# Issuing the store of a block's results from ScalarE instead of Pool, in a mixture-of-experts block

### What is the reference?

```python
def expert_block(args):
    xb, e = args                                   # 128 x 1024 rows of one expert
    gu = xb @ w_gate_up[e] + b_gate_up[e]
    gate, up = jnp.split(gu, 2, axis=-1)
    gate = jnp.minimum(gate, SWIGLU_LIMIT)
    up = jnp.clip(up, -SWIGLU_LIMIT, SWIGLU_LIMIT)
    act = (up + 1.0) * gate * jax.nn.sigmoid(SWIGLU_ALPHA * gate)
    return act @ w_down[e] + b_down[e]
ys = lax.map(expert_block, (xs, block_expert)).reshape(R, D)
out = jnp.zeros((T, D), h.dtype).at[row_tok].add(ys * row_gate[:, None])
```

### What does the change do?

The loop of ScalarE gets the store behind its copy, with a wait for the copy to be complete, and issues it on its own queue. Pool's `store` and the semaphore `ys_free` go; ScalarE waits on the store's own semaphore `yb_st` before it writes YS again, and the final gather's wait is raised by the 16 that Pool adds at the start.

```diff
@@ Pool @@
-            def store(i, back):
-                pl.wait_ge(yb_rd, i + (2 - back))
-                pl.dma_start(y_dram[bass.ds(i * BLK - back * BLK, BLK), :], YS).then_inc(yb_st, 16)
-                pl.wait_ge(yb_st, i * 16 + (1 - back) * 16)
-                pl.nop().then_inc(ys_free, 1)
-
             hold()
-            pl.nop().then_inc(ys_free, 1)
+            pl.nop().then_inc(yb_st, 16)
...
             with pl.Fori(1, last) as i:
                 column(2, i)
                 gather(2, i)
-                store(i, 1)
-            store(last, 1)
-            store(last, 0)
...
-                    pl.wait_ge(yb_st, total * 16)
+                    pl.wait_ge(yb_st, total * 16 + 16)
@@ ScalarE @@
                 a.wait_ge(ring_used, i * NS + nth(NS - 1))
-                a.wait_ge(ys_free, i + 1)
+                a.wait_ge(yb_st, i * 16 + 16)
                 a.activation(YS.rearrange("p (a n) -> p a n", a=2), PS[:, 4:6, :], ACT.Copy).then_inc(yb_rd, 1)
+                a.wait_ge(yb_rd, i + 2)
+                a.dma_start(y_dram[bass.ds(i * BLK, BLK), :], YS).then_inc(yb_st, 16)
```

More of the change, by code:

```diff
@@ L325, in block_kernel @@
         yb_st = sem("yb_st")
-        ys_free = sem("ys_free")
         yr_in = [sem(f"yr_in{r}") for r in range(16)]
```

### What does the profiler show before the change?

One profiled execution on the slowest core, in us unless ns is written; L12 is line 12 of the kernel. 1 busy time (PEld: TensorE's weight loads), 2 busy tenths in 40 slices (PEclk: granted clock), 3 DMA queues, 4 the chain that ended last, 5 costly groups with the idle time before them and its releaser, 6 DMA issues.

```text
span 2627.4 us, 36853 instructions
## 1 busy us (share of the span) xinstructions
PE 2456.8 (94%) x11506; PEld 1896.9 (72%) x11506; DVE 2214.8 (84%) x2538; ACT 1863.2 (71%) x2318; POOL 245.2 (9%) x427
## 2 busy tenths in 40 slices
PE   2999888889799999999999999999999999999987
PEld 1467755545477788888888888888887888877762
DVE  6634557836789999999999999999999999988966
ACT  2123434632278888889988988888888898888861
POOL 3000030000110000000000000000000000000006
PEclk8999989999799999999999999999999999999998
DMA  7613310031399792925973779101994666999978
GB/s 303 248 59 125 153 57 9 1 136 64 142 396 397 271 370 86 352 87 187 370 276 117 280 260 370 40 32 45 346 397 162 239 239 249 394 395 396 397 284 305
DMA packets 231200, 593.72 MB, mean 226 GB/s; under 512 B 12961, under 2 KB 14285, under 8 KB 227949
## 3 DMA queue, kind: packets, MB, share of 16 engines
q1 hardware_dynamic: 211568, 521.80, 52.9%
q0 software_dynamic: 19584, 71.31, 7.2%
HBM read 536.43 MB, written 56.64 MB: 226 GB/s over the span
## 4 chain that ended last, share of the span: by engine, by line
PE 59%; DMA 9%; DVE 6%; issue 5%; ACT 3%; SPq 2%; POOL 1%; DVEq 0%; ACTq 0%; POOLq 0%
PE PS L998 48%; DMA R<-in_b_gate_up_dram 8%; PE PS L962 4%; PE PS L689 4%; DVE Q L1773 2%; SPq L455 2%; POOL W L682 1%; PE PS L887 1%; ACT Q L1321 1%; PE PS L821 1%; ACT Q L1332 1%; PE PS L941 1%; DVE W L1648 1%; ACT W L1238 0%; ACT W L1259 0%
## 5 line engine op out<-in xcount | busy, mean ns | idle before, releaser
L998 PE MATMUL PS<-Q 128*128 128x512 f32 x4992 | 1202.5, 393 | 3.1 <-DVE Q L1773 1.2
L998 PEld LDWEIGHTS PS<-Q 128*128 128x128 f32 x4992 | 924.8, 188 | 195.6 <-issue 6.0
L1773 DVE TENSOR_TENSOR Q<-W,Q 128x1024 fp32r<-128x1024 f32 x832 | 978.4, 1220 | 42.4 <-ACT Q L1321 37.2
L1321 ACT ACTIVATE Q<-W 128x1024 fp32r<-128x1024 f32 x828 | 832.9, 1049 | 15.9 <-PE PS L998 13.9
L998 PE MATMUL PS<-more_ring,Q 128*128 128x512 f32 x2496 | 601.6, 390 | 10.3 <-DVE Q L1790 10.3
L998 PEld LDWEIGHTS PS<-more_ring,Q 128*128 128x128 f32 x2496 | 467.5, 188 | 112.4 <-DVE more_ring L1773 15.6
L1773 DVE TENSOR_TENSOR more_ring<-W,more_ring 128x1024 fp32r<-128x1024 f32 x416 | 498.3, 1220 | 2.8 <-ACT more_ring L1321 2.3
L1321 ACT ACTIVATE more_ring<-W 128x1024 fp32r<-128x1024 f32 x416 | 432.5, 1055 | 61.8 <-PE PS L998 59.3
L775 PE MATMUL PS<-Q 128*128 128x512 f32 (+1 forms) x768 | 165.3, 378 | 17.4 <-DVE Q L1498 9.7
L775 PEld LDWEIGHTS PS<-Q 128*128 128x128 f32 x768 | 137.9, 200 | 46.1 <-issue 15.1
L689 PE MATMUL PS<-ident,R 128*128 128x128 f32 x960 | 139.3, 281 | 31.0 <-DVE R L1802 10.5
(11 more groups left out here) (252 smaller groups left out, 1887.8 us busy)
## 6 DMA issues: line engine op xcount, KB each, us to landing
W<-in_w_gate_up_dram SPq DMA_DIRECT2D x256, 1024.0 KB, 14.0
W<-in_w_down_dram SPq DMA_DIRECT2D x64, 2048.0 KB, 14.5
R<-in_b_gate_up_dram SPq DMA_DIRECT2D x64, 512.0 KB, 13.2
expert_rows<-R POOLq DMA_DIRECT2D x52, 512.0 KB, 7.0
W<-in_w_ada_dram SPq DMA_DIRECT2D x24, 1024.0 KB, 7.5
expert_rows<-W SPq DMA_DIRECT2D x4, 4096.0 KB, 29.6
W<-in_w_in_dram SPq DMA_DIRECT2D x4, 2048.0 KB, 8.8
W<-in_x_dram SPq DMA_DIRECT2D x3, 2048.0 KB, 12.8
```

The source lines that it names most:

```text
L998: m = pe.matmul(PS[:, 2 * h + a, :], rows[:, k, :], piece[place(s)][:, a * 512:(a + 1) * 512], start=(h == 2 and k == 0 and step == 0), st ...
L1321: a.activation(hi[place(s)], raw[:, s % NS, :], ACT.Copy).then_inc(hi_done, 1 + skip)
L1773: v.tensor_tensor(lo[place(s)], raw[:, s % NS, :], hi[place(s)].bitcast(F32), ALU.subtract).then_inc(lo_done, 1 + skip)
```

### How long did it take before?

| quantity | before |
|---|---|
| median of 3 runs | 2628.81 us (2627.91 to 2630.02) |
| profiled execution | 2629.02 us, its span 2627.4 us |
| PE busy | 2456.8 us (94%) |
| DVE busy | 2214.8 us (84%) |
| ACT busy | 1863.2 us (71%) |
| POOL busy | 245.2 us (9%) |
| store of a block | 512 KB, x52, issued from POOL, 7.0 us to landing (median) |
| hardware DMA queue | 521.80 MB, 52.9% of the DMA engines' time |
| software DMA queue | 71.31 MB, 7.2% |

### What happened to the run time?

Change in run time: +3.8%.

| | before | after |
|---|---|---|
| median | 2628.36 us (2627.39 to 2630.02, 4 runs) | 2727.83 us (2724.53 to 2734.66, 4 runs) |
| ratio after to before | | 1.0381, 95% interval 1.036 to 1.0402 |
| span of the profiled execution | 2627.4 us | 2727.1 us |
| PE busy, DVE busy, ACT busy | 94%, 84%, 71% of the span | 91%, 81%, 68% |

What follows compares the result with a forecast made beforehand. TensorE was taken to bound the kernel in the expert blocks, busy for all of 300 us. The sum was 2628.8 + 9 (held issues) - 1 (last store) = 2637 us, with a range of 2625 to 2680 us.

Steps and rivals of the forecast that it cites:

- what stands in the open behind the wait: ScalarE at a block's end: 0.1 us wait, 0.4 us issue, about 0.5 us loop, 1.0 us in all.
- The slack behind it: At a block's end, 0.21 us of ScalarE's idle time and VectorE's 0.8 us stand behind the added 1.0 us.
- quiet block: An expert block without weights saturating the DMA engines; it was to end when it did before the change.
- The crowd at the DMA engines: Weights hold up ScalarE's store issue in 16 blocks, 1.6 us more stall each: 18 us at worst, 9 us likeliest.
- The microsecond at the end: At the kernel's end, the last store's issue without the hop to Pool saves about 1 us.

### Why was the prediction wrong?

The change was forecast to take 2637 us, within 2625 to 2680 us. It took 2727.83 us. That it would be slower was right; of the 99.5 us lost, 8 had been forecast.

**The step that failed: what stands in the open behind the wait.** The prediction saw that ScalarE would wait for its copy, issue the store and only then go round its loop, and put it at 1.0 us: 0.1 for the wait, 0.4 for the issue, 0.5 for the loop. The trace of the changed kernel has 0.17 us, 0.34 us and 2.03 us, 2.54 us in all. The first two terms were good; the loop's was a guess, four times too small. It could have been read from the trace of before: the two register loads of the loop's head took 0.28 us each, their arithmetic and checks 0.4 us together, and with the branch and the pauses between them the work lasted from 1395.5 to 1397.2 us, under two copies of 1 us. With 1.6 us for the loop the sum would have been 2.1 us, which is 1.1 us over the 1.0 us that the prediction let be taken up, and so an estimate of 56 us over the 51 boundaries. Most of the rest of the 2.03 us is register loads that took longer in the changed kernel (below).

**The main cause is this lost cover.** Before, the register work of the loop was done under ScalarE's copies; behind the wait nothing covers it, and 2.5 us of idle time a block cost the kernel 1.96 us, 51 times. The wait alone, with Pool still storing, made the kernel 37 us slower. With wait and store kept on ScalarE but the loop's branch and register loads moved ahead of them and of the copy, 30 of the 100 us were left: 0.58 us of idle time ahead of the copy, where the register work now had one copy less to lie under, and 0.64 us behind it. With the store issued by ScalarE behind the next block's first four copies of weights, where its wait is over before it is reached, nothing was left (2629.62 us, ratio 0.9998). Two more register loads in the loop cost 55 us in the changed kernel and 9 us in the kernel before, which has no wait. The Trainium skill describes where such a lead comes from (Advanced Engine Details and Errata, "Sequencer Loop"): the sequencer pushes the engine's instructions into a queue and reads on, and executes control instructions in its own microcode. The trace of before agrees: the loop's branch, at 1395.6 us, came ahead of the copy to YS, which stands before it in the program and started at 1396.39.

**The slack behind it had about the right size.** The prediction let about 1.0 us a block be taken up, 0.8 of it from VectorE's idle time. Over five kernels with gaps of different lengths, 0.4 to 0.8 us of each were. But a quiet block then does not end when it did: 2.47 us of idle time added, 0.5 us taken up, 1.96 us left. Part of what was taken up is ScalarE's own idle time: before its copies into more_ring it fell from 61.8 us to 21.0 in all.

**The crowd at the DMA engines, the term that carried the forecast, did not hold ScalarE up.** SyncE had needed 7.29 us for one issue while a block's copy ran, and 9 us were set aside in case ScalarE's issues were held up with it. In the changed kernel 20 of the 52 stores were indeed issued while an issue of SyncE's of over 1 us ran; the longest of these took 6.79 us:

```profile
2468.28 6.79 SPq L458 DMA_DIRECT2D R<-in_b_gate_up_dram  x1
...
2471.03 0.34 ACTq L1379 DMA_DIRECT2D expert_rows<-R  x1
```

No store's issue was held up. This is their line (ns least/median/most):

```profile
L1379 ACTq DMA_DIRECT2D expert_rows<-R x52: 339/343/413, 767.7 to 2649.3; - x52
```

The landing times of the store hardly differ either: 7.0 us from Pool, 6.6 us from ScalarE. The Trainium skill (DMA: Bandwidth & Descriptors, "Issuing engines are not separate DMA queues") says that DMAs of all issuers run on the same 16 DMA engines, and that issuing from several engines saves only sequencer time; these landing times fit that.

**The microsecond at the end was not saved.** The prediction took off about 1 us for the last store, which no longer passes through Pool. From the start of the last copy to YS to Pool's first step behind the last store took 6.04 us before (2549.92 to 2555.96) and 6.23 us after:

```profile
2648.12 1.02 ACT L1377 ACTIVATE R<-PS 128x1024 f32<-128x1024 f32 x1 [5.46 <-PE PS L988]
...
2649.32 0.34 ACTq L1379 DMA_DIRECT2D expert_rows<-R  x1
...
2654.35 0.19 POOL L523 TENSOR_TENSOR held<-mhalf 128x1 f32<-128x1 f32 x1 [90.12 <-DMA expert_rows<-R]
```

The issue began and ended earlier, but from then to Pool's step took 5.03 us, where it took 4.37 us with Pool's.

What stays open is how the 63 us between the wait alone (37 us) and the whole change (100 us) divide. ScalarE's idle time grew by 1.0 us a block between the two. The traces show two things in it: the issue itself, 0.34 us, and the loop's two register loads, which took 0.43 and 0.51 us on average in place of 0.28 each, 0.38 us together. No run held one of the two fixed. It is also open how far TensorE's 26 us of longer busy time, at a slightly lower clock, lengthened the kernel.

### What carries over to other kernels?

A wait that an engine makes for its own last instruction can cost far more than its latency: here the semaphore came less than 0.2 us behind the copy's end, and 51 such waits alone cost 37 us. Everything that the sequencer used to do under that instruction, loop branch, register loads, address arithmetic, comes into the open. So before a store moves onto a compute engine's queue, read the register lines behind that point, and add them to the issue. If the engine is near its limit, put wait and store a few instructions later, and not at a loop's edge: here that took the cost from 100 us to none, though also with no gain: the kernel whose store is issued there by ScalarE and the one whose store is issued by Pool take the same time.

### What did the runs show of the hardware?

- Register loads took longer right behind a store issued on the same engine's queue. They took 273 to 303 ns in the kernel before, and the same with the wait alone and with the loads ahead of the store; in the kernel after (ns least/median/most):

```profile
L1383 ACTq TENSOR_LOAD <-EBI x51: 273/370/657, 728.8 to 2583.2; - x51
...
L1384 ACTq TENSOR_LOAD <-EBI x51: 277/445/1166, 729.4 to 2583.9; - x51
```

  Whether the shared queue does this, or the first moments of the store's traffic, no run separates. The Trainium skill (DMA: Bandwidth & Descriptors, "Latency and other measured facts") puts the floor of a `tensor_load` at about 600 ns. The loads here, from EBI, which holds each block's expert, were down to 273 ns, and the measurement decides.
- Long issues stayed with their issuer: SyncE's took up to 6.8 us each while ScalarE issued its store on its own queue in at most 413 ns.
- The granted clock of TensorE was 1.00 in the stretch 1300 to 1600 us before and with the wait alone (the upper of its two levels, 2.4 GHz, throughout), and 0.99 after, where TensorE idled 15 us of the 300, against 7 with the wait alone. Over the whole span TensorE was busy 26 us longer after; how much of that is in the 100 us was not isolated.
